# Two values projections of a two-block transformer kernel computed with tokens on the partitions instead of computed transposed and turned

### Which function is being tuned?

```python
h = rmsnorm(x, norm_mix[l])
z = h @ w_in[l]
hq, hf, hi, hgate, aq, ak, av, g_hg, g_at = jnp.split(z, offsets, axis=-1)
o_hg = hgrn2(hq, hf, hi, lower_bounds[l]).astype(x.dtype)
...
# hgrn2, per chunk of 64 tokens:
o_intra = jnp.einsum('bnhcs,bnhsv->bnhcv', a, v_c)          # v_c: chunks of hi
state = dl[..., None] * state + jnp.einsum('bhck,bhcv->bhkv', ks, vs)
...
h = rms_norm(x, g_attn_pre[l]) * (1.0 + scale_a[:, None]) + shift_a[:, None]
proj = h @ w_in[l]
d_q, d_k, d_v, s_q, s_k, s_v, i_q, i_k, i_w = parts
...
# differential_attention, per block of 128 queries:
attn = p1 - lam * p2
return jnp.einsum('bhqk,bkhd->bqhd', attn.astype(v.dtype), v)   # v: d_v
```

### Which lines change?

The two groups of panels of `hi` (first block) and the two of `d_v` (second block) go from steps and narrow steps to `across`: activations stationary, weights moving, tokens on partitions. ScalarE copies the sums with `hg_values` and `values_out`, the turns through the identity and their copies go, and `tok` is half as wide. The eleven steps of the first block become nine steps and two across; the eight narrow steps of the second become six and two across. In the short last step of the first projection VectorE's totals come at half 5 instead of half 7, and ScalarE's `spread` copies move from that step to the one before. At the start of the first feed-forward part a turn and the low parts of `hs` are put in another order, and at the start of the second one half panel's `wl` is put behind the first parts of the normed rows. The rest of the diff, left out here, renumbers semaphore counts.

```diff
@@ -62,14 +62,15 @@
         self.wide = len(steps) if wide is None else wide
 
 
-L1 = Layer(None, [4] * 11)
+L1 = Layer(None, [4] * 11, wide=9)
 LG = Layer(L1, [4] * 8, wide=0)
 LY = Layer(LG, [2] * 8)
 L4 = Layer(LY, [4] * 4, wide=0)
 LF1 = Layer(L4, [4] * 32, wide=16)
 L7 = Layer(LF1, [4] * 3)
-L7N = Layer(L7, [4] * 8, wide=0)
-L8A = Layer(L7N, [2] * 4, wide=0)
+L7N = Layer(L7, [4] * 6, wide=0)
+L7V = Layer(L7N, [4] * 2, wide=0)
+L8A = Layer(L7V, [2] * 4, wide=0)
 L8B = Layer(L8A, [2] * 4, wide=0)
 LF2 = Layer(L8B, ([4] * 12) * 2 + [4] * 6 + [3] * 4, wide=22)
 N_PANELS = LF2.panel + sum(LF2.steps)
@@ -227,7 +228,7 @@
         scan1 = at("scan1", [P, T], F32, 121)
         dl = at("dl", [P, 4, 4], F32, 122)
 
-        tok = at("tok", [P, 2, 4, P], F32, 172)
+        tok = at("tok", [P, 2, 2, P], F32, 172)
         att = at("att", [P, 2, T], F32, 176)
         st = at("st", [P, 2, 3, P], F32, 178)
         smw1 = at("smw1", [P, 4, 2, SC], F32, 96)
@@ -451,9 +452,7 @@
 
         def narrow_tile(i, n):
 
-            if i < 8:
-                return (Z_SQ, Z_SQ + 4, Z_DQ, Z_DQ + 4, Z_DK, Z_DK + 4, Z_DV, Z_DV + 4)[i] + n
-            return 4 * (i - 8) + n
+            return (Z_SQ, Z_SQ + 4, Z_DQ, Z_DQ + 4, Z_DK, Z_DK + 4)[i] + n
 
         def bank(t, n):
 
@@ -636,17 +635,24 @@
             pe.wait_ge(sem("hs_lo"), ND)
             pe.wait_ge(sem("cols_ready"), 3)
             step(4, 0, 1, 0, FULL, from_hs)
-            for i in range(1, 3):
-                for s in range(2):
-                    step(4 * s, 8 * i, s, 2 * i, FULL, from_hs)
+            def normed_part(k, c0):
+                return hs[:, k, c0:c0 + P]
+
+            for s in range(2, 4):
+                step(4 * s, 0, s, 0, FULL, from_hs)
+            for d in range(2):
+                pe.wait_ge(tile_summed, 20 + 4 * d)
+                across(d, 16 + 4 * d, 4, 4 * d, normed_part)
             for s in range(6, 10):
-                step(4 * s, 0, s, 0, FULL, from_hs)
+                if s < 8:
+                    pe.wait_ge(sem("v_ready"), 2 * s - 10)
+                step(4 * s, 0, s - 2, 0, FULL, from_hs)
 
             def query_sums():
-                pe.wait_ge(tile_summed, 4 * 11 + 4)
+                pe.wait_ge(tile_summed, 4 * 9 + 4)
                 pair_sums(PN_Q, 4)
 
-            step(40, 0, 10, 0, FULL[:2], from_hs, after={3: query_sums})
+            step(40, 0, 8, 0, FULL[:2], from_hs, after={3: query_sums})
             def hg_turn(h):
                 e = h % 4
                 pe.wait_ge(sem("hg_prepared"), 4 * h + 4)
@@ -656,9 +662,7 @@
                     pe.wait_ge(sem("hg_tok"), h)
                     pe.wait_ge(sem("hg_att"), h)
                 for i in range(2):
-                    nc.tensor.transpose(ps[:, 4, i * P:(i + 1) * P], z[:, Z_HI + h, i * P:(i + 1) * P], ident[:])
-                for i in range(2):
-                    mm = nc.tensor.transpose(ps[:, 4, (2 + i) * P:(3 + i) * P], ed[:, e, i * P:(i + 1) * P], ident[:])
+                    mm = nc.tensor.transpose(ps[:, 4, i * P:(i + 1) * P], ed[:, e, i * P:(i + 1) * P], ident[:])
                 mm.then_inc(sem("hg_turned"), 1)
                 for i in range(2):
                     mm = nc.tensor.matmul(ps[:, 5, i * P:(i + 1) * P], eb[:, e, i * P:(i + 1) * P],
@@ -669,13 +673,15 @@
                 pe.wait_ge(sem("hg_tok"), h + 1)
                 if h:
                     pe.wait_ge(sem("hg_state"), 3 * h)
+                else:
+                    pe.wait_ge(sem("v_ready"), 4)
                 for c in (0, 2, 1):
                     r = half(c)
                     if c == 1:
 
                         pe.wait_ge(sem("hg_kv"), 2 * h + 1)
-                    mm = nc.tensor.matmul(ps[:, 6, c * P:(c + 1) * P], tok[r, h % 2, 2 + c // 2, :],
-                                          tok[r, h % 2, c // 2, :], start=True, stop=True)
+                    mm = nc.tensor.matmul(ps[:, 6, c * P:(c + 1) * P], tok[r, h % 2, c // 2, :],
+                                          z[r, Z_HI + h, c // 2 * P:c // 2 * P + P], start=True, stop=True)
                     if c:
                         mm.then_inc(sem("hg_kv"), 1)
 
@@ -686,7 +692,7 @@
                     pe.wait_ge(sem("hg_out"), h)
                 o = ps[:, 7, 0:T]
                 for i in range(2):
-                    nc.tensor.matmul(o[:, i * P:(i + 1) * P], tok[:, h % 2, i, :], att[:, h % 2, i * P:(i + 1) * P],
+                    nc.tensor.matmul(o[:, i * P:(i + 1) * P], z[:, Z_HI + h, i * P:(i + 1) * P], att[:, h % 2, i * P:(i + 1) * P],
                                      start=True, stop=False)
                     for c in range(max(1, 2 * i), 2 * i + 2):
                         mm = nc.tensor.matmul(o[:, 64 * c:64 * c + 64], st[:, h % 2, c - 1, :],
...
@@ -837,12 +843,12 @@
                         pe.wait_ge(sem("rooted"), 1)
                     step(LF1.panel + 4 * s, 32 * c, t + s, 0, FULL, from_hs,
                          split=(sem("hs_lo"), ND * FILL_FFN) if (c, s) == (0, 0) else None,
-                         after={2: out_turn_after(3), 4: factors_across} if (c, s) == (0, 0) else {})
+                         after={1: out_turn_after(3), 4: factors_across} if (c, s) == (0, 0) else {})
                 pe.wait_ge(tile_summed, 4 * (t + 4) + 4)
                 for d in range(4):
                     if d == 2:
                         pe.wait_ge(tile_summed, 4 * (t + 4) + 8)
-                    across(4 + 4 * c + d, LF1.panel + 32 * c + 16 + 4 * d, 4, (4, 6, 0, 2)[d], ff_part,
+                    across(6 + 4 * c + d, LF1.panel + 32 * c + 16 + 4 * d, 4, (4, 6, 0, 2)[d], ff_part,
                            split=(sem("ff_lo"), 16 * c) if d == 0 else None, apart=4 if (c, d) == (3, 3) else 0)
 
             for c in range(4):
...
@@ -906,16 +912,6 @@
                 for j in range(2):
                     mix(ps[:, 6, j * T:(j + 1) * T], vts, pt1[:, 2 * (u % 2) + j, :]).then_inc(DSA["mixed"], 1)
 
-            def diff_values(tiles, b):
-
-                pe.wait_ge(sem("proj_copied"), 28 if tiles[0] < 4 else 32)
-                for i, t in enumerate(tiles):
-                    for kt in range(2):
-                        mm = nc.tensor.transpose(ps[:, b + i // 2, (2 * kt + i % 2) * P:(2 * kt + i % 2 + 1) * P],
-                                                 z[:, Z_DV + t, kt * P:(kt + 1) * P], ident[:])
-                    if i % 2:
-                        mm.then_inc(sem("v_turned"), 1)
-
             def diff_scores(u):
                 pe.wait_ge(sem("rope_done"), 16 if u < 4 else 18)
                 if u:
@@ -928,14 +924,10 @@
 
             def diff_turn(u):
                 pe.wait_ge(DIFF["weighted"], 4 * (u + 1))
-                if u == 0:
-                    pe.wait_ge(sem("v_ready"), 5)
+                if u:
+                    pe.wait_ge(DIFF["pt_ready"], u)
                 else:
-                    pe.wait_ge(DIFF["pt_ready"], u)
-                if u == 4:
-                    pe.wait_ge(sem("v_ready"), 6)
-                if u == 5:
-                    pe.wait_ge(sem("v_ready"), 7)
+                    pe.wait_ge(DSA["out_hi"], 4)
                 for i in range(3):
                     mm = nc.tensor.transpose(ps[:, 6, i * P:(i + 1) * P], smw1[:, u % 4, 0, i * P:(i + 1) * P],
                                              ident[:])
@@ -943,6 +935,7 @@
 
             def diff_mix(u):
                 pe.wait_ge(DIFF["pt_ready"], u + 1)
+                pe.wait_ge(sem("v_ready"), 9 if u < 4 else 11)
                 if u:
                     pe.wait_ge(DIFF["out_hi"], u)
                 mix(ps[:, 7, 0:T], vtd[:, :, u, :], pt1[:, u % 2, :]).then_inc(DIFF["mixed"], 1)
@@ -961,19 +954,10 @@
                     dsa_mix(DSA_UNITS[n - 7])
                 if n in DIFF_UNITS:
                     diff_scores(DIFF_UNITS[n])
-                if n == 81:
-                    pe.wait_ge(DSA["out_hi"], 4)
-                    diff_values((0, 1, 2, 3), 6)
                 if n - 6 in DIFF_UNITS:
                     diff_turn(DIFF_UNITS[n - 6])
                 if n - 7 in DIFF_UNITS:
                     diff_mix(DIFF_UNITS[n - 7])
-                if n == 89:
-                    pe.wait_ge(DIFF["pt_ready"], 4)
-                    diff_values((4, 5), 6)
-                if n == 91:
-                    pe.wait_ge(DIFF["pt_ready"], 5)
-                    diff_values((6, 7), 6)
                 if n == 94:
                     pe.wait_ge(DIFF["masked"], 16)
                     pair_sums(PN_DIFF, 4, part=PN_DIFF[0:2])
@@ -1014,8 +998,11 @@
                     mm.then_inc(half_used, 1)
                     heads_of_second(2 * (p - L7.panel) + h)
 
-            for i in range(8):
+            for i in range(6):
                 narrow_step(i)
+
+            def values_part(k, c0):
+                return hs[:, k, c0:c0 + P]
 
             def dsa_part(k, c0):
                 return hs[:, k, c0:c0 + P]
@@ -1026,20 +1013,24 @@
             def heads_after(n):
```

(147 more changed lines are left out.)

### Where does the old version spend its time?

The page is one execution under the profiler, slowest core; times in us unless marked ns, Lnnn a source line. Parts: engine busy times, 40 slices in busy tenths (PEclk is TensorE's granted clock), DMA queues, the critical chain, the costliest instruction groups (busy, mean ns, idle before and its releaser), DMA issues.

```text
span 2545.6 us, 35671 instructions
## 1 busy us (share of the span) xinstructions
PE 2508.0 (99%) x14449; PEld 2182.2 (86%) x14449; DVE 1796.8 (71%) x2490; ACT 1245.7 (49%) x1861; POOL 0.2 (0%) x4
## 2 busy tenths in 40 slices
PE   8999999999999999999999999999899999999998
PEld 7888999988888888888887899988788888888887
DVE  6556658588788788888888767675866656665555
ACT  6456446455544344444444544575544444443453
POOL 0000000000000000000000000000000000000000
PEclk9999999999999999999999999999899999999999
DMA  7555444788878878879788554545577667656553
GB/s 263 186 189 173 147 133 152 274 296 306 272 250 299 298 260 303 290 252 329 267 281 305 173 171 159 151 164 203 176 236 235 230 202 238 223 198 204 195 182 132
DMA packets 349892, 572.69 MB, mean 225 GB/s; under 512 B 29417, under 2 KB 174135, under 8 KB 348831
## 3 DMA queue, kind: packets, MB, share of 16 engines
q1 hardware_dynamic: 302828, 449.44, 53.9%
q10 hardware_dynamic: 46899, 120.97, 13.5%
HBM read 560.63 MB, written 8.60 MB: 224 GB/s over the span
## 4 chain that ended last, share of the span: by engine, by line
PE 97%; DVE 1%; ACT 1%; DMA 0%; issue 0%; ACTq 0%; DVEq 0%; SPq 0%
PE ps L481 32%; PE ps L485 16%; PE ps L510 10%; PE ps L512 10%; PE ps L511 10%; PE ps L793 3%; PE ps L1008 3%; PE ps L794 2%; PE ps L795 2%; PE ps L1009 2%; PE ps L1010 2%; PE ps L872 1%; PE ps L590 0%; DVE wl L1755 0%; PE ps L677 0%; ACT wh L1081 0%
## 5 line engine op out<-in xcount | busy, mean ns | idle before, releaser
L1755 DVE TENSOR_TENSOR wl<-raw,wh 128x1024 fp32r<-128x1024 f32 x856 | 1041.1, 1224 | 709.6 <-ACT wh L1081 707.3
L1081 ACT ACTIVATE wh<-raw 128x1024 fp32r<-128x1024 f32 x856 | 900.2, 1059 | 1100.8 <-PE ps L485 518.7
L481 PE MATMUL ps<-hs,wh 128*128 128x512 f32 x3280 | 1034.9, 397 | 2.3 <-DVE hs L1806 1.7
L485 PEld LDWEIGHTS ps<-hs,wl 128*128 128x128 f32 x3280 | 617.0, 188 | 146.6
L485 PE MATMUL ps<-hs,wl 128*128 128x256 f32 x3280 | 646.0, 278 | 0.0
L481 PEld LDWEIGHTS ps<-hs,wh 128*128 128x128 f32 x3280 | 501.3, 189 | 4.2 <-DVE hs L1806 1.9
L510 PE MATMUL ps<-wh,ff 128*128 128x512 f32 x864 | 336.3, 389 | 0.0
L511 PE MATMUL ps<-wl,ff 128*128 128x512 f32 x864 | 336.2, 389 | 0.0
L512 PE MATMUL ps<-wh,ff 128*128 128x512 f32 x864 | 336.2, 389 | 0.0
L512 PEld LDWEIGHTS ps<-wh,ff 128*128 128x128 f32 x864 | 162.2, 188 | 33.8
L511 PEld LDWEIGHTS ps<-wl,ff 128*128 128x128 f32 x864 | 162.2, 188 | 33.4
(11 more groups left out here) (297 smaller groups left out, 2326.1 us busy)
## 6 DMA issues: line engine op xcount, KB each, us to landing
raw<-w_down SPq DMA_DIRECT2D x108, 1024.0 KB
raw<-w_in SPq DMA_DIRECT2D x80, 1024.0 KB
raw<-w_up SPq DMA_DIRECT2D x64, 1024.0 KB
ada_w<-w_ada ACTq DMA_DIRECT2D x96, 512.0 KB, 6.0
ada_more<-w_ada ACTq DMA_DIRECT2D x96, 512.0 KB, 6.5
raw<-w_gate SPq DMA_DIRECT2D x88, 512.0 KB
raw<-w_up SPq DMA_DIRECT2D x88, 512.0 KB
raw<-w_in SPq DMA_DIRECT2D x72, 512.0 KB
```

Source lines behind the costliest of these rows:

```text
L481: nc.tensor.matmul(ps[0:m, b, :], wh[:, slot, w0:w0 + m], rhs(n, k), start=k == 0, stop=False)
L485: mm = nc.tensor.matmul(ps[0:m, b, 0:T], wl[:, slot, w0:w0 + m], rhs(n, k)[:, 0:T], start=False, stop=k == 4 * panels - 1)
L1081: nc.scalar.activation(wh[:, h % WH_SLOTS, :], raw[:, slot, HALF * q:HALF * (q + 1)], ACT.Copy).then_inc(wh_ready, 1)
L1755: nc.vector.tensor_tensor(wl[:, h % WH_SLOTS, :], raw[:, slot, HALF * q:HALF * (q + 1)], wh[:, h % WH_SLOTS, :], ALU.subtract).then_inc(wl ...
```

### How long did it take before?

| | before |
|---|---|
| median of 3 runs | 2545.1 us (2545.09 to 2547.51) |
| the profiled execution's own time | 2547.39 us |
| its span | 2545.6 us |
| TensorE (PE) busy | 2508.0 us, 99% |
| VectorE (DVE) busy | 1796.8 us, 71% |
| ScalarE (ACT) busy | 1245.7 us, 49% |
| share of PE in the chain that ended last | 97% |
| one half panel's `wl` on DVE (L1755) | 1224 ns |
| PE's waits for f_rows (L1867, at the start of the second feed-forward part) | 8.6 us in 3 waits |
| the last 16 turns of values in the second block (L914) | x16, between 1666.3 and 1706.2 us |

### What was expected?

TensorE was taken to bound the kernel; 2.5 (narrow steps) + 3.5 (turns) + 5.4 (stall and dip) + 2 (feed-forward heads) = 13.4 us, shaded by 1 us, gave 2533 us, range 2527 to 2540 us.

### Did it help?

Change in run time: -0.43%.

The kernel after took 2534.61 us in the median of 5 runs (2534.1 to 2536.48), against 2545.19 us (2545.09 to 2547.51) for the kernel before on the same chip: 10.6 us less. The ratio is 0.9957 with a 95% interval of 0.9946 to 0.9968, which is 8 to 14 us. The profiled execution after took 2535.12 us with a span of 2533.1 us, 12.5 us shorter than the profiled span before (2545.6 us).

A forecast was written before the change was run, and what follows sets the result against it.

The forecast's parts named there:

- turns of the first block's values: First block: 16 turns go, at 0.11 us each; 1.8 us of the 3.5 us for both blocks.
- first block's values as across instead of steps: First block's values projection: two steps stream 49,152 columns, as an across does, so nothing was counted.
- second block's values as across, and their turns: Second block's values projection: 2.5 us for two narrow steps becoming across, 1.8 us for 16 turns; 4.3 us.
- head of the first feed-forward part: Start of the first feed-forward part: reordering saves about 1 us, nearly one low part of 1.22 us.
- head of the second feed-forward part: Start of the second feed-forward part: reordering saves about 1 us, nearly one low part of 1.22 us.
- shaded to 12.4 us: Whole kernel: 1 us taken off the 13.4 us sum, since one of the waits may only move.
- the stall: First gate step: TensorE's 2.0 us wait for VectorE's totals and the 3.4 us clock dip behind it vanish; 5.4 us.
- the new waits would be harmless: Values' copies are done about one panel group before first use; an across makes less VectorE work than a step.
- feared starving of panels by ScalarE: After each across, ScalarE feeds late: two 4 us stalls with dips give 2552 us; chance of slower 0.04.

### Why was the prediction nearly right in its total, and where its steps missed?

The main cause of the measured outcome is that work left the sequence of TensorE, which is busy for 99% of the span before and after: 288 products fewer, because two values projections now come out in the form in which they are used and need no turns. That is 6.7 us (1.04 + 1.75 + 3.93) of the 12.5 us between the two profiled executions. The second cause is a wait of 2.0 us for VectorE's totals at the first gate step, which went. It is 5.15 us of them, because a clock dip stood behind it in the profiled execution, and 2.45 us in the medians of the kernel before with and without it. The parts are:

| part | forecast | measured in the traces |
|---|---|---|
| wait at the first gate step, with the clock dip behind it | 5.4 us | 5.15 us with the dip; 2.16 us without it |
| turns of the first block's values | 1.8 us | 1.75 us |
| first block's values as across instead of steps | 0 | 1.04 us |
| second block's values as across, and their turns | 4.3 us | 3.93 us (3.56 us when changed alone) |
| head of the first feed-forward part | 1 us | 1.14 us |
| head of the second feed-forward part | 1 us | 0.22 us |
| sum | 13.4 us, shaded to 12.4 us | 13.2 us |

The sum takes the stall with its dip; without the dip the parts make 10.2 us. The 1.04 us of the first block's values and the 1.14 us of the first head are differences of traces alone: no run changed either by itself.

The forecast of 2533 us was 1.6 us under the measured 2534.61 us, within its range of 2527 to 2540 us; the kernel became faster by 10.6 us in the median where 12 us was said. That the total is so near is in part luck: the stall, the second block's values and one head were put too high, the first block's values too low, and 1 us was taken off for another reason.

The step that was mis-sized is the stall. It said that the 2.0 us wait for VectorE's totals brings the lower clock with it, and counted 2.0 + 3.4 = 5.4 us. The wait was read rightly. With only the totals put back to their old place, behind two more low parts, TensorE waits 2.0 us again and the gate steps are 5.18 us longer than in the kernel after; with only ScalarE's spread copies put back, the wait is 0.4 us and they are 0.53 us longer. So it is VectorE's order, two low parts of 1.22 us ahead of the totals, that makes the wait. But the dip is not tied to it. With totals and spread copies both put back, the same 2.0 us wait was followed by a granted clock of 1.00, and the gate steps were 2.16 us longer; nine executions of that kernel fell into six between 2536.4 and 2537.9 us and three between 2540.3 and 2541.1 us. The forecast read the price from one profiled execution, which had the dip and took 2547.39 us, 2.2 us more than its median. Without the wait the 11 executions of the kernel before with early totals and early spread copies stayed within 1.6 us (2542.1 to 2543.7 us), and their median was 2.45 us under that of the kernel before. That the slower executions of the kernel before are those with the dip fits these numbers, but only one of them was profiled, so it isn't shown. Nor is this dip the only thing that varies: every profiled kernel also has its clock at 0.50 for some us between 1386 and 1404 us, between 1780 and 1808 us and at the end, and with only the second block's values changed such stretches cost 0.85 and 0.88 us more than in the kernel before.

The dip was also priced too high. At the 1.2 GHz level the starts of products of 256 columns are 0.215 us apart (the lines below, from the dip in the kernel before), and 0.12 us at 2.4 GHz, which is less than a factor of two. 6.8 us at that level cost 3.0 us, and not 3.4 us: that is the difference of the gate steps between the kernel with only the totals late, which had the dip, and the one with totals and spread copies late, which did not.

```profile
266.79 0.41 PE L794 MATMUL ps<-hs,wl 128*128 128x256 f32 x1
267.00 0.41 PE L795 MATMUL ps<-hs,wh 128*128 128x256 f32 x1
```

The Trainium skill ("TensorE: Matmul & The Clock Gate", What's actually happening) states that the clock gate takes only two values, half and full rate, and that the number of slow products at the start of one and the same kernel differs from run to run. The rows here agree with the first: wherever the clock was lowered throughout a window, it stood at 0.50. Of the second they show something near it and not the same: the same wait of 2.0 us was followed by the lower clock in three kernels and not in a fourth.

That the first block's values would gain nothing was wrong in the other direction. The count of columns is equal (64 x 768 = 96 x 512 = 49,152), but a step needs 128 products for them and an across 96: two groups took 44.59 us as steps and 43.55 us as across. The columns alone do not give the time; each product costs some nanoseconds beside them (two of 256 columns take 0.24 us and one of 512 takes 0.227 us, so about 13 ns by this estimate). The forecast used just this for the second block, where both forms also stream 49,152 columns a group, and left it out for the first. By its own distances, which also give an estimate, two steps take 128 x 0.227 + 128 x 0.12 = 44.4 us and two across 192 x 0.227 = 43.6 us, a gain of 0.8 us.

The second block's values gained nearly what was forecast (4.3 us), by way of longer products (one start every 0.227 us for 512 columns against 0.12 us for 256) and 16 fewer turns. Changed alone in the kernel before, they shortened that attention by 3.56 us, from 333.98 to 330.42 us; in the whole change it was 3.93 us. The 0.4 us between the two is a shorter wait for `pt`, which ScalarE writes (0.8 and 0.4 us), and TensorE's busy time fell by 3.7 us in both. Why this is 0.6 us less than the forecast stays open.

At the head of the second feed-forward part the forecast took 1 us for a reordering that mostly moved a wait. The turned rows come 1.13 us sooner, since one low part stands behind them now, and the first step starts that much sooner. Then TensorE waits 0.35 and 0.49 us for low parts of `hs` within the step, where VectorE is behind. The stretch to the second step went from 32.38 to 32.16 us, and with the low part put back in the kernel after it was 32.63 us. How much the reordering is worth depends on the clock behind the waits for rows: the four profiled kernels with the old order took 32.38 to 33.26 us, and the four with the new one 32.15 to 32.17 us, so it is 0.2 to 1.1 us.

That the new waits would be harmless was right: between 200 and 620 us of the span after, which holds the gate steps and the first attention, TensorE waited 0.2 us in all, and between 1620 and 1785 us, where the second block's values are made and used, 0.4 us. The feared starving of panels by ScalarE did not occur: no wait for `wh` or `wl` is among TensorE's waits after. The time named for that case, 2552 us, does not follow from its terms, since 2533 us with two stalls of 4 us and two dips of 3.4 us is 2547.8 us.

### What carries over to other kernels?

When the bounding engine is busy nearly all the time, add up stretches of its own sequence between fixed instructions in both traces; where the clock stayed at 1.00, such stretches repeat within 0.02 us in this case (198.81 us in three kernels that are alike there, 197.67 or 197.68 us in five), while the runs differ by 2 us and more. A stretch with the lower clock in it does not repeat so well: the same code took 32.38 us and 33.26 us. A layout that brings a result out in the form in which it is used saves the turns on the bounding engine, and longer products save the fixed part of each. A short wait on TensorE can have a second price, the lower clock behind it, but it did not follow each time here: read the wait from the profile, and price the dip as a term that may or may not come, with the spread of the times beside it.

### What was not expected of the hardware?

A wait of 2.0 us on TensorE was followed by 6.8 us at half clock in three of the profiled kernels that had it (the one before, the one with the totals late, and the one with only the second block's values changed), and by none in a fourth (the one with totals and spread copies both late). Products of 512 columns start 0.227 us apart, and those of 256 columns 0.12 us, so half the columns take 53% of the time; at the lower clock 256 columns take 0.215 us. The head of the second feed-forward part took 32.17 us with the clock at 0.84 on average and 32.16 us at 0.88 in two kernels that are alike there: where TensorE would otherwise wait for VectorE's low parts (0.84 us in the second, none in the first), the lower clock cost nothing. In the order of the kernel before, where TensorE has no such waits, it did: the same code took 32.38 us at 0.85 and 33.26 us at 0.82.
